# Second raw buffers for two of the four weight units, and two key searches moved to a later step

**Profiler page.** One profiled execution on the slowest core, in us unless ns is written; L12 is line 12 of the kernel. 1 busy time (PEld: TensorE's weight loads), 2 busy tenths in 40 slices (PEclk: granted clock), 3 DMA queues, 4 the chain that ended last, 5 costly groups with the idle time before them and its releaser, 6 DMA issues.

```text
span 2543.6 us, 32835 instructions
## 1 busy us (share of the span) xinstructions
PE 2098.7 (83%) x11162; PEld 1495.9 (59%) x11162; DVE 1368.3 (54%) x2201; ACT 792.6 (31%) x1058; POOL 1388.6 (55%) x882
## 2 busy tenths in 40 slices
PE   5989999999899999984678878876777777777776
PEld 4889989998899999984334434422233322323222
DVE  6376676666542222248856746755445444444444
ACT  4556666666356554342011011011100100001000
POOL 2445555455689888756656565644444434333432
PEclk9999999999899999997889989999999999999999
DMA  8888888888656665637999999999999999999997
GB/s 239 205 222 208 224 209 220 223 214 223 183 177 186 186 186 183 218 125 297 359 395 377 387 409 368 390 421 376 422 421 422 422 421 421 422 422 422 422 422 292
DMA packets 295308, 784.77 MB, mean 309 GB/s; under 512 B 16484, under 2 KB 215860, under 8 KB 228660
## 3 DMA queue, kind: packets, MB, share of 16 engines
q0 software_dynamic: 86976, 585.14, 61.6%
q1 hardware_dynamic: 208260, 198.72, 25.2%
HBM read 733.47 MB, written 2.10 MB: 289 GB/s over the span
## 4 chain that ended last, share of the span: by engine, by line
DMA 44%; PE 16%; issue 14%; POOL 12%; DVE 8%; ACT 5%; POOLq 0%; SPq 0%; DVEq 0%; ACTq 0%
DMA mem_b<-in_peer_v,route 20%; POOL wlo L410 10%; DMA gain<-in_peer_u,route 9%; PE ps L741 8%; DMA wlo<-raw_all 7%; DMA raw_all<-in_w_in 6%; PE ps L499 2%; PE ps L501 2%; PE ps L500 2%; ACT whi L772 1%; ACT wlo L774 1%; POOL mem_b L433 1%; DMA mem_a<-in_peer_u,route 1%; DVE gain L1560 1%; DVE mem_a L1469 1%
## 5 line engine op out<-in xcount | busy, mean ns | idle before, releaser
L741 PE MATMUL ps<-mem_b,rinv 128*128 128x512 f32 x1920 | 916.3, 624 | 330.0 <-DMA mem_b<-in_peer_v,route 241.2
L741 PEld LDWEIGHTS ps<-mem_b,rinv 128*128 128x128 f32 x1920 | 361.2, 197 | 866.8 <-issue 474.5
L410 POOL TENSOR_TENSOR wlo<-raw_all,whi 128x1024 fp32r<-128x1024 f32 x264 | 705.4, 2678 | 165.6 <-ACT whi L772 164.9
L499 PE MATMUL ps<-h_split,whi 128*128 128x272 f32 (+1 forms) x2064 | 608.6, 295 | 43.2 <-DMA wlo<-raw_all 24.3
L501 PE MATMUL ps<-h_split,wlo 128*128 128x272 f32 (+1 forms) x2064 | 593.4, 288 | 0.0
L500 PE MATMUL ps<-h_split,whi 128*128 128x272 f32 (+1 forms) x2064 | 592.3, 287 | 0.0
L433 POOL DMA_INDIRECT mem_b<-in_peer_v,route x248 | 277.5, 1119 | 499.1 <-PE ps L741 435.8
L772 ACT ACTIVATE whi<-raw_all 128x1024 fp32r<-128x1024 f32 x356 | 374.6, 1057 | 486.9 <-PE ps L501 348.7
L1560 DVE CUSTOM_DVE_ANT_0 gain<-gain,rows 128x2048 f32<-128x2048 f32 x120 | 284.7, 2373 | 272.1 <-DMA gain<-in_peer_u,route 263.8
L499 PEld LDWEIGHTS ps<-h_split,whi 128*128 128x128 f32 x2064 | 394.3, 191 | 61.9 <-issue 27.1
L500 PEld LDWEIGHTS ps<-h_split,whi 128*128 128x128 f32 x2064 | 394.0, 191 | 5.1 <-issue 4.8
(11 more groups left out here) (253 smaller groups left out, 2030.4 us busy)
## 6 DMA issues: line engine op xcount, KB each, us to landing
raw_all<-in_w_in SPq DMA_DIRECT2D x196, 512.0 KB, 4.7
wlo<-raw_all POOLq DMA_DIRECT2D x92, 512.0 KB, 5.4
raw_all<-in_w_in SPq DMA_DIRECT2D x64, 256.0 KB, 4.7
raw_all<-in_ssd_out SPq DMA_DIRECT2D x32, 512.0 KB, 3.4
raw_all<-in_cf_out SPq DMA_DIRECT2D x32, 512.0 KB, 3.4
raw_all<-in_w_o SPq DMA_DIRECT2D x32, 512.0 KB, 3.5
raw_all<-in_peer_wq SPq DMA_DIRECT2D x32, 512.0 KB, 14.9
mem_b<-in_peer_v,route POOLq DMA_INDIRECT x248, 15.2
```

The lines of the kernel that those rows point to most:

```text
L410: pool.tensor_tensor(wlo[q][:, :, :], raw[q][:, :, :], f32(whi[q][:, :, :]), ALU.subtract).then_inc(lo_ready[q], 1)
L499: pe.matmul(o, w_hi, hi, start=(k == 0), stop=False)
L741: last = pe.matmul(v_bank(tile_v, c), diag[b], vbuf[b][:, c * 512:(c + 1) * 512], start=False, stop=False, skip_group_check=True)
```

**Old kernel.**

| what | value |
|---|---|
| time, median of 3 runs | 2539.28 us (2533.16 to 2542.4) |
| profiled execution, its own time | 2545.54 us |
| span of the profile | 2543.6 us |
| TensorE busy | 2098.7 us (83%) |
| VectorE busy | 1368.3 us (54%) |
| ScalarE busy | 792.6 us (31%) |
| GpSimd busy | 1388.6 us (55%) |
| HBM read | 733.47 MB |

**Computes.**

```python
h = layer_norm(concat(meta, x))
z, xbc, dt, cf_in, gates = split(h @ w_in)          # w_in: 2048 x IN_COLS
xbc = silu(causal_dwconv4(xbc)); y = ssd_chunked(...); y = gated_rmsnorm(y, z)   # 8 groups
c = c_val * sigmoid(c_gate); c = silu(layer_norm(causal_dwconv31(c)))
m = (sigmoid(g_ssd) * (y @ ssd_out) + sigmoid(g_cf) * (c @ cf_out)) @ w_o
h = layer_norm(alpha * h + m)
# PEER, 8 heads, 16384 single-neuron experts
q = h @ peer_wq
s = q . peer_keys                                   # per head two lists of 128 scores
top_s, top_i = top_k(s, 16)
best_s, best_j = top_k(16 x 16 sums of the two lists, 16); idx = expert numbers
act = gelu(h . peer_u[idx]) * softmax(best_s)
out = layer_norm(alpha * h + sum_k act * peer_v[idx])
```

**Modification.** The buffer `spare`, used so far only by the `peer_u` gathers, becomes a second raw buffer for units 0 and 2 of slabs 0 to 44; even slabs take `raw[q]`, odd ones the second. Their loads wait for the remainder of the slab two before. The loops over groups and over slabs are unrolled by two. In PEER, the scores of tile 1 of heads 0 and 1 are copied to a place of their own, and their searches go from before step 0 and from step 1 (k = 2) to step 7 (k = 3 and 6). The GpSimd subtractions of step 0 move from k = 4 to 7 to k = 10 to 13, and the first four `peer_u` gathers of step 1 wait for the use that really frees their buffer. The exponentials of tile 1 are made in one instruction ahead of step 9.

```diff
+        second_raw = [spare[:, i * KU * SW:(i + 1) * KU * SW].rearrange("p (k n) -> p k n", k=KU) for i in range(2)]
+        late_scores = mem_a[:, 7680:8192].rearrange("p (a b) -> p a b", a=4)
+        raw_in_turn = {q: [sem(f"raw_in_turn{q}_{par}") for par in range(2)] for q in BY_DMA}
+        def turn_of(s, turn):
+            return (s % 2, s // 2 + 1) if turn is None and isinstance(s, int) and s < S_ADD else turn
+        def raw_buffer(q, turn):
+            if q in BY_DMA and turn and turn[0]:
+                return second_raw[BY_DMA.index(q)]
+            return raw[q]
...
+            def raw_free(s, q, before, turn):
+                if q in BY_DMA and turn:
+                    if not (isinstance(s, int) and s < 2):
+                        low_done(sp, s - 2, q, "group")
+                elif not (isinstance(s, int) and s == 0):
+                    low_done(sp, s - 1, q, before)
+                settle(sp)
+
+            def load(s, w, at, before="late", turn=None):
+                turn = turn_of(s, turn)
                 for q in range(UNITS):
-                    if not (isinstance(s, int) and s == 0):
-                        low_done(sp, s - 1, q, before)
-                        settle(sp)
-                    sp.dma_start(raw[q][:, :, :], unit_rows(w, q, at, SW)).then_inc(raw_loaded[q], 16)
+                    raw_free(s, q, before, turn)
+                    sp.dma_start(raw_buffer(q, turn)[:, :, :], unit_rows(w, q, at, SW)).then_inc(
+                        raw_landed(s, q, turn)[0], 16)
...
                 for k in range(TOPK):
                     b = k % UB
-                    if scores and 4 <= k < 4 + UNITS:
-                        low_parts(s + (S_WQ + 2), (k - 4,))
+                    low_at = 10 if isinstance(s, int) and s == 0 else 4
+                    if scores and low_at <= k < low_at + UNITS:
+                        low_parts(s + (S_WQ + 2), (k - low_at,))
...
                     elif tile_u is not None:
-                        pool.wait_ge(u_used, s * TOPK + (k - UB + 1))
+                        if isinstance(s, int) and s == 1 and k < UB:
+                            pool.wait_ge(u_used, TOPK - NF + k + 1)
+                        else:
+                            pool.wait_ge(u_used, s * TOPK + (k - UB + 1))
...
+            def sc_copy_by_tile(h):
+                act.wait_ge(sc_done, h + 3)
+                for t, dst in ((0, scs[h][:, 0:2, :]), (1, late_scores[:, 2 * h:2 * h + 2, :])):
+                    last = act.activation(dst, ps[:, 2 + h, 2 * t * NK:2 * (t + 1) * NK].rearrange(
+                        "p (a b) -> p a b", a=2), ACT.Copy)
+                last.then_inc(sc_copied, 1)
...
             find_experts(0, 0, [0])
+            dve.wait_ge(topk_done, 3)
             dve.tensor_copy(ixu[:, 0, :], idx[:, 0, :]).then_inc(ix_staged, 1)
-            find_experts(0, 0, [1])
...
-                    if k == 2 and isinstance(s, int) and s == 1:
-                        find_experts(1, 1, [1])
+                    if isinstance(s, int) and s == PH - 1 and k in (3, 6):
+                        find_experts(k // 3 - 1, k // 3 - 1, [1])
```

More of the change, by code:

```diff
@@ L283, in last_tile_landed, with group_turn, raw_landed @@
             eng.wait_ge(landed, before + 16 * (k // NF + 1))
+        def turn_of(s, turn):
+            return (s % 2, s // 2 + 1) if turn is None and isinstance(s, int) and s < S_ADD else turn
+        def group_turn(h, r, j):
+            o = 5 * r + S_GROUP + j
+            return o % 2, h * 5 + (o // 2 + 1)
+        def raw_buffer(q, turn):
+            if q in BY_DMA and turn and turn[0]:
+                return second_raw[BY_DMA.index(q)]
+            return raw[q]
+        def raw_landed(s, q, turn):
+            if q in BY_DMA and turn:
+                return raw_in_turn[q][turn[0]], turn[1] * 16
+            return raw_loaded[q], (s + 1 - (S_ADD if q in BY_DMA else 0)) * 16
         def low_done(eng, s, q, stage):
@@ L311, in unit_rows, with load_bc @@
                 return w[q * KU * P:(q + 1) * KU * P, ds(at, n)].rearrange("(k p) n -> p k n", p=P)
-            def load(s, w, at, before="late"):
-                for q in range(UNITS):
-                    if not (isinstance(s, int) and s == 0):
-                        low_done(sp, s - 1, q, before)
-                        settle(sp)
-                    sp.dma_start(raw[q][:, :, :], unit_rows(w, q, at, SW)).then_inc(raw_loaded[q], 16)
-            def load_bc(s, g):
-                for q in range(UNITS):
[L324 to L328, removed]
+            def raw_free(s, q, before, turn):
+                if q in BY_DMA and turn:
+                    if not (isinstance(s, int) and s < 2):
[5 more added lines that the diff above has]
+                turn = turn_of(s, turn)
+                for q in range(UNITS):
+                    raw_free(s, q, before, turn)
+                    sp.dma_start(raw_buffer(q, turn)[:, :, :], unit_rows(w, q, at, SW)).then_inc(
+                        raw_landed(s, q, turn)[0], 16)
+            def load_bc(s, g, turn=None):
+                turn = turn_of(s, turn)
+                for q in range(UNITS):
+                    raw_free(s, q, "group", turn)
+                    dst = raw_buffer(q, turn)
+                    sp.dma_start(dst[:, :, 0:P], unit_rows(w_in, q, g * P + OFF_XBC + D, P)).then_inc(
+                        raw_landed(s, q, turn)[0], 16)
+                    sp.dma_start(dst[:, :, P:SW], unit_rows(w_in, q, g * P + OFF_XBC + D + GROUPS * P, P)).then_inc(
                         c_cols_loaded[q], 16)
@@ L343, in _, with load_group @@
             sp.dma_start(dboth, A["ssd_d"][0].partition_broadcast(P)).then_inc(param_loaded, 16)
[L344 to L353, removed]
+            def load_group(h, r, before="group"):
+                g = h * 2 + r
+                load(g * 5 + S_GROUP, w_in, g * SW + OFF_XBC, before, group_turn(h, r, 0))
+                load_bc(g * 5 + (S_GROUP + 1), g, group_turn(h, r, 1))
+                load(g * 5 + (S_GROUP + 2), w_in, g * SW + OFF_VAL, "group", group_turn(h, r, 2))
+                load(g * 5 + (S_GROUP + 3), w_in, g * SW, "group", group_turn(h, r, 3))
+                load(g * 5 + (S_GROUP + 4), w_in, g * SW + OFF_CGATE, "group", group_turn(h, r, 4))
+            load_group(0, 0, "first")
+            with sp.Fori(0, GROUPS // 2 - 1) as h:
+                load_group(h, 1)
+                load_group(h, 2)
+            load_group(GROUPS // 2 - 1, 1)
             def load_pair(i, before, between):
@@ L411, in low_parts, with add_raw @@
                         lo_ready[q], 1)
-            def add_raw(s, q):
+            def add_raw(s, q, par=0):
                 if isinstance(s, int) and s == 0:
@@ L418, in add_raw @@
                 settle(pool)
-                pool.dma_start(f32(wlo[q][:, :, :]), raw[q][:, :, :], accum_op=ALU.add).then_inc(lo_landed[q], 16)
+                pool.dma_start(f32(wlo[q][:, :, :]), raw_buffer(q, (par,))[:, :, :], accum_op=ALU.add).then_inc(
+                    lo_landed[q], 16)
             for q in range(UNITS):
                 add_raw(0, q)
[L423 to L428, removed]
+            with pool.Fori(0, (S_ADD - S_GROUP) // 2) as i:
+                for o in (S_GROUP, S_GROUP + 1):
+                    for q in range(UNITS):
+                        if q in BY_DMA:
+                            add_raw(i * 2 + o, q, o % 2)
+                        else:
+                            low_parts(i * 2 + o, (q,))
             with pool.Fori(S_ADD, S_WQ + 2) as s:
@@ L762, in _, with high_parts @@
             act.nop().then_inc(sc_copied, 2)
-            def high_parts(s, units=range(UNITS), bc=None, negated=False):
+            def high_parts(s, units=range(UNITS), bc=None, negated=False, turn=None):
+                turn = turn_of(s, turn)
                 for q in units:
-                    act.wait_ge(raw_loaded[q], s * 16 + 16)
+                    act.wait_ge(*raw_landed(s, q, turn))
                     if bc is not None:
@@ L771, in high_parts @@
                         act.wait_ge(unit_done, s * UNITS + (q + 1 - UNITS))
-                    act.activation(whi[q][:, :, :], raw[q][:, :, :], ACT.Copy).then_inc(hi_ready, 1)
+                    act.activation(whi[q][:, :, :], raw_buffer(q, turn)[:, :, :], ACT.Copy).then_inc(hi_ready, 1)
                     if negated and (q in BY_DMA or isinstance(s, int) and s == 0):
-                        act.activation(wlo[q][:, :, :], raw[q][:, :, :], ACT.Copy, scale=-1.0).then_inc(neg_ready, 1)
+                        act.activation(wlo[q][:, :, :], raw_buffer(q, turn)[:, :, :], ACT.Copy, scale=-1.0).then_inc(
+                            neg_ready, 1)
             def sqrt_table():
@@ L826, in table_copies, with group @@
                 act.activation(edec[:, :], T1[:, 6 * HEADS:7 * HEADS], ACT.Copy).then_inc(tabs_copied, 1)
-            def group(g, first=False):
+            def group(h, r, first=False):
```

(66 more changed lines are left out.)

**Predicted.** TensorE was taken as nearly the bound in the groups (busy 263.67 of 280 us), the gathers as the bound in PEER. Savings of 8 + 6 = 14 us off 2539.28 gave 2525 us, range 2509 to 2538.

**Outcome.** New time over old: 0.9956, so close to no change.

The kernel after took 2531.74 us (median of 20 runs, 2523.54 to 2540.39), the kernel before 2542.39 us (20 runs, 2533.16 to 2551.7). The ratio is 0.9956, with a 95% interval of 0.9946 to 0.9967: 10.65 us less by the medians. The profiled execution after took 2536.27 us, with a span of 2534.4 us.

A forecast was written before the change was run, and what follows sets the result against it.

The forecast's parts named there:

- Buffers: 8 us forecast: Groups: a second raw buffer takes the 512 KB reload out of a unit's loop; counted as 8 us saved.
- the other loop: Groups: unit done, rounded copy, negated copy, DMA add, unit again; claimed to stay, so only half of 16.4 us counted.
- half of the 16.4 us for added remainders: Groups, 80 to 650 us: TensorE's waits for added remainders of units 0 and 2; half, 8 us, counted as saved.
- the waits for ScalarE and for the convolution: Groups, 80 to 650 us: TensorE's waits, put at 7.3 us for ScalarE and 8.4 for the convolution, claimed not touched.
- The risk named for a slower outcome: Groups: adds land 1 to 2 us later, TensorE loses 20 us net, 2559 us; slower by over 0.5% given 0.07.
- PEER: 6 us forecast: PEER: about 8 of 11 us lost at the start come back, less 2 us charged to step 7; 6 us.
- about 8 us come back: PEER start, 1190 to 1220 us: of about 11 us lost by the DMA engines, about 8 regained.
- step 7 costs 2: PEER step 7: takes two searches of about 10 us each, with four buffers in flight; charged 2 us.
- The search ahead of step 0: PEER start: without this search of tile 1 the dot products can begin about 10 us sooner.
- The second search: PEER step 1: moving this search frees as much as the first, about 10 us.

**Why the prediction was right, and where its steps were off.**

The kernel was forecast at 2525 us, 14 us below before, and measured at 2531.74, 10.65 us below. That is 0.44% faster, so the outcome lies in the band "within 0.5%", which was given 0.38, and not in "faster by over 0.5%", which was given 0.55. The forecast had two causes, buffers in the groups and searches away from the start of PEER, and each is there when made alone: with the buffers alone the kernel took 2536.28 us against 2546.07 (ratio 0.9959, 0.994 to 0.9978), and with only the two searches moved 2539.95 us (ratio 0.9959, 0.9937 to 0.998). These are the main causes of the measured gain: reloads that no longer hold up ScalarE and with it TensorE, and searches that no longer stand before the first dot products.

**Buffers: 8 us forecast, about 9 us in the groups.** It was said that the reload leaves the loop of a unit and that the other loop, TensorE done, two copies, DMA add, TensorE again, keeps half of the wait. The traces agree: ScalarE's wait for reloads from 80 to 640 us fell from 99.3 to 14.5 us, and its wait for TensorE rose from 112.8 to 194.7 us. What was wrong is the wait that it was to save. The forecast took half of the 16.4 us for added remainders as the saving, and said that the waits for ScalarE and for the convolution were not touched. Over the traces with one raw buffer and with two, the wait for added remainders fell by 2.9 us (means of 17.3 and 14.4), and the wait for ScalarE by 6.5 us (10.7 and 4.2). So a term put at nothing brought two thirds, the term that was counted brought about a third of its 8 us, and that the sum came out near 8 is luck. The forecast also had the two waits exchanged: the 8.4 us were ScalarE's, and the 7.3 us VectorE's, for the state of the scan and not for the convolution.

The lines show how the reload reached TensorE. ScalarE works its list in order; in the kernel before, the rounded copy of the last unit waited 2.71 us for its reload, the activation that empties the sums came behind it, and TensorE waited 1.86 us for that:

```profile
183.54 1.06 ACT L772 ACTIVATE whi<-raw_all 128x1024 fp32r<-128x1024 f32 x1 [2.71 <-DMA raw_all<-in_w_in]
185.91 0.60 ACT L868 ACTIVATE mem_a<-ps 128x512 f32<-128x512 f32 x1
186.64 0.39 PE L499 MATMUL ps<-h_split,whi 128*128 128x272 f32 x1 [1.86 <-ACT mem_a L868]
```

In the kernel after, at the same place of the same group:

```profile
176.88 1.06 ACT L811 ACTIVATE whi<-raw_all 128x1024 fp32r<-128x1024 f32 x1 [1.11 <-DMA raw_all<-in_w_in]
179.98 0.39 PE L537 MATMUL ps<-h_split,whi 128*128 128x272 f32 x1 [0.83 <-ACT mem_a L909]
```

Over half of the gain came early: by ScalarE's square, an instruction near the end of each group, it was 1.8 us ahead of the first one and 3.8 us up to the second, and after that 0.6 us a group.

**Adds that land later.** The risk named for a slower outcome was that loads issued a slab ahead delay each add by 1 to 2 us, and that TensorE then waits at nearly all of them. The median add did take 7.1 us instead of 5.4, but the adds that TensorE waits for took 6.4 to 8.3 us before and 6.9 to 8.2 after, and the waits became fewer, 9 instead of 13. With the loads of two of the four units cut to a quarter the median add took 5.7 us, the wait for adds fell from 13.8 to 1.8 us, and a group took 69.5 us instead of 71.9. So the loads beside the adds are one thing that still holds the groups. The Trainium skill, DMA: Bandwidth & Descriptors, section "Queues, rings and completion order", says that each DMA engine goes round the queues that have work, packet by packet; the traces are in line with it, as the adds, issued by GpSimd, take longer when more loads of SyncE lie beside them, but they do not show the order of the packets.

A second thing meets at the same unit. From the third group on, TensorE waits in each group of the kernel after for one add above all, 1.5 to 2.4 us. GpSimd issues that add 2.8 to 3.8 us after the negated copy is done, because its subtraction ahead of the add is stretched to 6.7 to 7.8 us beside VectorE's work; in the kernel before the same subtraction took 4.8 to 5.4 us. One group of the kernel after:

```profile
284.80 7.75 POOL L442 TENSOR_TENSOR wlo<-raw_all,whi 128x1024 fp32r<-128x1024 f32 x1 [0.15 <-ACT whi L811]
292.51 0.87 POOL L451 DMA_DIRECT2D wlo<-raw_all  x1
300.26 0.39 PE L537 MATMUL ps<-h_split,whi 128*128 128x272 f32 x1 [2.43 <-DMA wlo<-raw_all]
```

The same place with the lighter loads:

```profile
211.41 7.53 POOL L443 TENSOR_TENSOR wlo<-raw_all,whi 128x1024 fp32r<-128x1024 f32 x1 [0.38 <-ACT whi L812]
218.90 0.87 POOL L452 DMA_DIRECT2D wlo<-spare  x1
224.59 0.39 PE L538 MATMUL ps<-h_split,whi 128*128 128x272 f32 x1 [0.16 <-DMA wlo<-spare]
```

There the subtraction is as long and the add as late, but the add is done 5.7 us after its issue instead of 7.7, and TensorE waits 0.16 us. An add issued 3 us sooner might do the same; no run shows it.

**Not foreseen: a part is given back between the groups and PEER.** With two raw buffers the groups end 11 us sooner on average, but ScalarE's first sigmoid of the next stage only 9.9 us and its last one 6.4 us sooner, and the first gather of PEER 6.7 us. Up to the first sigmoid the clock is lower: 0.93 in the three traces with two buffers and full loads and in one of the four with one, 1.00 in the other three. After the first sigmoid a GpSimd subtraction stands still while VectorE runs its taps, the multiply-adds of the convolution, and with the buffers this meets a unit that TensorE needs. GpSimd and then VectorE in the kernel before, and the same in the kernel after:

```profile
665.13 14.01 POOL L410 TENSOR_TENSOR wlo<-raw_all,whi 128x1024 fp32r<-128x1024 f32 x1 [3.13 <-ACT whi L772]
...
662.02 14.91 DVE L1182 SCALAR_TENSOR_TENSOR gain<-mem_a,cfw,gain 128x256 f32<-128x256 f32 x38
```

```profile
640.04 9.27 POOL L442 TENSOR_TENSOR wlo<-raw_all,whi 128x1024 fp32r<-128x1024 f32 x1 [0.49 <-ACT whi L811]
...
672.30 13.04 POOL L442 TENSOR_TENSOR wlo<-raw_all,whi 128x1024 fp32r<-128x1024 f32 x1 [0.52 <-ACT whi L811]
...
638.31 8.79 DVE L1234 SCALAR_TENSOR_TENSOR gain<-mem_a,cfw,gain 128x256 f32<-128x256 f32 x22
666.09 17.06 DVE L1234 SCALAR_TENSOR_TENSOR gain<-mem_a,cfw,gain 128x256 f32<-128x256 f32 x38
```

Subtractions that take 2.4 us alone took 9 to 14 us. TensorE's waits from 640 to 1020 us in the kernel after:

```profile
PE ps L537 <- POOL wlo L442: 7.8, 2, 5.8
PE ps L537 <- DMA wlo<-raw_all: 5.9, 2, 4.2
```

All three traces with two raw buffers and full loads show the same 7.8 us behind GpSimd, and 365.0 to 365.4 us from the first sigmoid to the last; the four with one buffer show 2.3 to 5.0 us, and 359.7 to 364.6. With two buffers and the lighter loads, where the two meet at another moment, it is 1.2 us and 355.8. That fits, but some loads of this stage were lighter too, and no run took the conflict alone away, so this cause is read from traces.

**PEER: 6 us forecast; the steps it named give 5 to 7, the whole stage more.** It was said that the searches stand in front of the dot products that free the buffers, that about 8 us come back and that step 7 costs 2. Seen from the first gather, the 33rd starts 7.8 to 9.0 us sooner than in the kernel before, and step 7 takes 81.5 to 82.6 us instead of 79.5: both sizes were near. How the 8 us come about was in part wrong. The search ahead of step 0 was taken to delay the dot products by 10 us; without it they started 5.9 us instead of 18.2 us after the indices were staged, 12.3 us sooner. The second search was said to free as much again in step 1, and it did not: with the whole PEER part the 17th gather, the first of step 1, starts 10.6 to 11.3 us sooner, and the 33rd only 7.8 to 9.0. With the two searches alone moved it is 5.6 us at the 17th and 6.9 at the 33rd. The other 5 us at the 17th come with GpSimd's later subtractions and the looser wait, which the forecast did not count.

From the first gather to the end the four kernels with the whole PEER part took 1365.2 to 1374.1 us, mean 1370.5, and the two without it 1385.5 and 1377.2, mean 1381.3, which is 10.8 us. Those last two have the same PEER part and differ by 8.3 us, so 10.8 is no sharp figure; what is beyond the start and step 7 falls in steps 2 to 6, whose times scatter by several us, and stays open. By the whole time the PEER part alone brought 11.9 us in 4 runs and 5.9 us in 12 runs on another chip.

The stage means give 6.7 + 10.8 = 17.5 us, the medians of the two sets of 20 runs 10.65 us, and six more runs of the whole change on another chip a ratio of 0.9931 (0.9904 to 0.9957). Single traces with the same groups lie up to 16 us apart at the first gather, so whether the two parts add in full is open.

**What to carry to other kernels.**

A buffer more takes one loop away: before counting the gain, write down the time of the loop that stays, and ask what the earlier loads will slow, here a median DMA add of 5.4 us that became one of 7.1. Ask too what stands behind the waiting instruction on its engine: the second buffer saved TensorE more through the activation behind ScalarE's copy than through the weights themselves. Work of an engine that stands between the first data and the first freed buffer delays the stage, here 5.6 us by the 17th gather for a search without which the dot products began 12 us sooner, while the same work in a step bound by transfers is nearly free, here 2 to 3 us for two searches. And one trace of each kernel does not split a gain of half a per cent by stage; the reading of one pair of traces, 3 us for the groups and next to nothing for the kernel, was refuted by the run with the buffers alone, 10 us, and by seven traces, which give the groups about 9 us.

**What the runs showed of the hardware.**

GpSimd and VectorE block one another here, and in one direction far beyond one instruction. A subtraction of 2.4 us lasted 14.01 us in the kernel before, beside 38 taps of VectorE that ran back to back for 14.91 us, and it ended 2.2 us after them. In the groups of the kernel after, from 80 to 620 us, 24 of 74 subtractions took over 4 us, where 8 did before. It goes the other way too, in the search of tile 1 before step 0 (kernel before):

```profile
1165.99 3.13 DVE L1469 TENSOR_TENSOR mem_a<-mem_a,iota 128x256 f32<-128x256 f32 x1
...
1166.45 2.38 POOL L410 TENSOR_TENSOR wlo<-raw_all,whi 128x1024 fp32r<-128x1024 f32 x1
```

The comparison of line 1469 took 3.1 us, where the same one takes 0.42 us with no subtraction beside it; the whole search kept VectorE for about 18 us, and that of one tile of head 1, with no subtraction beside it, for 11 us. The Trainium skill, SBUF — State Buffer, section "SBUF: two separate sides", says that an instruction of VectorE with two inputs in SBUF and a GpSimd instruction that reads SBUF share one pair of ports, held exclusively for a whole instruction. The trace agrees that one blocks the other, and differs in how long: GpSimd was kept out not for one instruction of VectorE but until the run of 22 or 38 short ones was over.

The granted clock dips in single groups: a mean of 0.96 of the full 2.4 GHz in one group of 76.74 us, whose neighbour at 1.00 took 72.48 us. Executions of the same groups ended them 11 us apart, at 626.2 to 637.5 us, and dips of this kind are a part of that.
